# The experts of a decoder trunk as fp32 matmuls in four 32-column tiles, instead of three-part fp32r matmuls on the full array

### Which function is being tuned?

```python
D_MODEL = 1024
SEQ = 256
N_EXPERTS = 8
TOP_K = 2
D_FF_EXPERT = 3584
...
def moe_swiglu(h, router_w, w_gate, w_up, w_down):
    ...
    logits = (h @ router_w).astype(jnp.float32)
    top_val, top_idx = lax.top_k(logits, TOP_K)
    wts = jax.nn.softmax(top_val, axis=-1)
    gate = jnp.sum(jax.nn.one_hot(top_idx, N_EXPERTS, dtype=jnp.float32) * wts[..., None], axis=-2)

    def run(args):
        xc, gc = args
        a = jnp.einsum('nd,edf->nef', xc, w_gate)
        u = jnp.einsum('nd,edf->nef', xc, w_up)
        hid = jax.nn.silu(a) * u * gc[..., None].astype(xc.dtype)
        return jnp.einsum('nef,efd->nd', hid, w_down)
...
```

### What does the change do?

The eight experts no longer split their weights. TensorE multiplies fp32 by fp32 from the landed units, in 128x32 tiles: four matmuls of 256 columns each, one per 32 output partitions, follow one another, and each holds one group of 32 slots and one block of 256 hidden (or output) columns. There are 96 slots (three groups) for each expert and not 128, with further passes if an expert has more tokens. An expert has three steps of 1024 hidden columns and one of 512; in that last one gate and up share a round of tiles. The ring for the experts has 14 units, eight of them where w_hi and w_lo were. ScalarE keeps the SiLU and the copies of the transposed hidden values; VectorE keeps the product and adds the partial results of w_down into y_e. An expert's y_e is stored by 12 DMAs of SyncE and not by one of GpSimd. In the first pass all eight experts are written out on every engine. The last expert's result is spread to the tokens by 12 matmuls of 256 columns and not by 4 of 512. A 1 MB unit of weights is used by 24 matmuls of 256 columns in fp32, where it was 12 of 512 columns in fp32r.

```diff
-STEPS = D_E // 512
-CAPACITY = P
+STEPS = 4
+WIDE = 1024
+LANES = 32
+GROUPS = 3
+CAPACITY = GROUPS * LANES
+PASSES = -(-T // CAPACITY)
+SPREADS = ((0, 0, (0, 1, 2)), (0, 1, (3,)), (1, 1, (0, 1)), (1, 2, (2, 3)), (2, 2, (0,)), (2, 3, (1, 2, 3)))
...
-PER_EXPERT = 6 * STEPS
+PER_EXPERT = 42
+RING = 14
...
+            deep = mb("deep", [P, RING - RAW, UNIT])
+            pick = mb("pick", [P, 2, TT, CAPACITY])
+            gated = mb("gated", [P, TT, CAPACITY])
             x_rows = mb("x_rows", [P, D])
             y_back = mb("y_back", [P, TT, 2, D])
-            sel_hi = mb("sel_hi", [P, KC, P], F32R)
-            sel_lo = mb("sel_lo", [P, KC, P], F32R)
-            y_e = mb("y_e", [P, D])
-            e_silu = mb("e_silu", [P, 512])
-            e_hid = mb("e_hid", [P, 512])
-            eT_hi = mb("eT_hi", [P, 4, P], F32R)
-            eT_lo = mb("eT_lo", [P, 4, P], F32R)
+            sel = mb("sel", [P, KC, CAPACITY])
+            y_e = mb("y_e", [P, GROUPS * 256])
+            e_silu = mb("e_silu", [P, GROUPS * 256])
+            e_hid = mb("e_hid", [P, GROUPS * 256])
+            eT = mb("eT", [P, STEPS, 2 * GROUPS, P])
...
+        def ring(k):
+            n = k % RING
+            if n < RAW:
+                return raw[:, (MOE_U + n) % RAW, :]
+            m = n - RAW
+            if m < 2 * SPLIT:
+                m = (MOE_U + m // 2) % SPLIT + SPLIT * (m % 2)
+            return deep[:, m, :]
+        def each_expert(engine, half, body):
+            if half == 0:
+                for i in range(EXPERTS):
+                    body(i, half)
+            else:
+                body(0, half)
+                with engine.Fori(1, EXPERTS - 1) as i:
+                    body(i, half)
+                body(EXPERTS - 1, half)
+        def job(block, group):
+            q = GROUPS * block + group
+            return q % 4, q // 4
+        gate_end, up_end = (4, 12, 24, 34), (8, 16, 28, 36)
+        flat = psum[:, :, :].rearrange("p b c -> p (b c)")
+        GATE, UP, DOWN, TURN = 0, 1024, 2048, 3072
+        y_at = (0, 512, 256)
+        down_end = (20, 32, 42)
...
+            def load_ring(k, src, i, half):
                 first = isinstance(i, int) and i == 0
+                if not first or half or k >= RING:
+                    sp.wait_ge(ring_used, i * PER_EXPERT + (MOE_UNITS * half + k - RING + 1))
+                elif k < RAW:
+                    sp.wait_ge(lo_ready, MOE_U + k - RAW + 1)
+                else:
+                    sp.wait_ge(unit_used, MOE_U - SPLIT + min((k - RAW) // 2 + 1, SPLIT))
+                sp.dma_start(ring(k).rearrange("p (a b) -> p a b", a=src.shape[1]), src).then_inc(ring_landed[k % RING], 16)
...
+                k = 0
+                for j in range(STEPS + 1):
+                    if j < STEPS:
+                        for w in (eg, eu):
+                            for hf in range(4 if j < STEPS - 1 else 2):
+                                if j < STEPS - 1:
+                                    src = w[:, 2 * hf:2 * hf + 2, WIDE * j:WIDE * j + WIDE]
+                                else:
+                                    src = w[:, 4 * hf:4 * hf + 4, WIDE * j:D_E]
+                                load_ring(k, src, i, half)
+                                k += 1
                     if j:
-                        down(i, j - 1, base + 6 * j + 4, i)
-                    elif not first:
-                        down(i - 1, STEPS - 1, base + 4, i)
-                    if j == 4 and not last:
-                        sp.wait_ge(x_stored, 64 * (half + 1))
-                        sp.wait_ge(gather_done, i + (EXPERTS * half + 1))
-                        sp.dma_start(x_rows[:, :], x_sent[bass.ds(i * P + P, P), :]).then_inc(x_rows_landed, 16)
-            def expert_stream(half, start):
-                expert_units(start - 2, 0, half)
-                with sp.Fori(1, EXPERTS - 1) as i:
-                    expert_units(start - 2, i, half)
-                expert_units(start - 2, EXPERTS - 1, half, True)
-                for hf in range(2):
-                    r = 512 * (STEPS - 1) + 256 * hf
-                    load_unit(sp, start + MOE_UNITS - 2 + hf,
-                              moe_w_down[0, EXPERTS - 1, r:r + 256, :].rearrange("(k p) n -> p k n", p=P))
-            expert_stream(0, MOE_U)
+                        for hf in range(4 if j < STEPS else 2):
+                            r = WIDE * (j - 1) + 256 * hf
+                            load_ring(k, moe_w_down[0, bass.ds(i, 1), r:r + 256, :].rearrange("a (k p) n -> p (a k) n", p=P), i, half)
+                            k += 1
+                            if k == 18 and not first:
+                                store_y(i - 1, half)
+                            if k == 20 and not last:
+                                sp.wait_ge(x_stored, 64 * (half + 1))
+                                sp.wait_ge(gather_done, i + (EXPERTS * half + 1))
+                                sp.dma_start(x_rows[0:CAPACITY, :], x_sent[bass.ds(i * CAPACITY + CAPACITY, CAPACITY), :]).then_inc(x_rows_landed, 16)
...
+                def silu(i, j):
+                    n = s0 + j
+                    act.wait_ge(ring_used, i * PER_EXPERT + (MOE_UNITS * half + gate_end[j]))
+                    act.wait_ge(e_hid_ready, i * STEPS + (n + 1))
+                    if j < STEPS - 1:
+                        nc.scalar.activation(e_silu[:, :], flat[:, GATE:GATE + GROUPS * 256], ACT.Silu).then_inc(e_silu_ready, 1)
+                    else:
+                        nc.scalar.activation(e_silu[:, 0:256], flat[:, GATE:GATE + 256], ACT.Silu)
+                        nc.scalar.activation(e_silu[64:128, 256:512], flat[0:64, GATE + 512:GATE + 768], ACT.Silu).then_inc(e_silu_ready, 1)
+                def turned(i, j):
+                    act.wait_ge(e_T, i * STEPS + (s0 + j + 1))
+                    turns = 6 if j < STEPS - 1 else 3
+                    nc.scalar.activation(eT[:, j, 0:turns, :].rearrange("p g c -> p (g c)"), flat[:, TURN:TURN + P * turns], ACT.Copy).then_inc(eT_ready, 1)
...
+                def hidden(i, j):
+                    n = s0 + j
+                    dve.wait_ge(e_silu_ready, i * STEPS + (n + 2))
+                    dve.wait_ge(ring_used, i * PER_EXPERT + (MOE_UNITS * half + up_end[j]))
+                    if j or half or not isinstance(i, int) or i:
+                        dve.wait_ge(e_T, i * STEPS + n)
+                    if j < STEPS - 1:
+                        V.tensor_tensor(e_hid[:, :], e_silu[:, :], flat[:, UP:UP + GROUPS * 256], ALU.mult).then_inc(e_hid_ready, 1)
+                    else:
+                        V.tensor_tensor(e_hid[:, 0:256], e_silu[:, 0:256], flat[:, UP:UP + 256], ALU.mult)
+                        V.tensor_tensor(e_hid[64:128, 256:512], e_silu[64:128, 256:512], flat[64:128, GATE + 512:GATE + 768], ALU.mult).then_inc(e_hid_ready, 1)
+                def add_y(i, n):
+                    part = flat[:, DOWN:DOWN + GROUPS * 256]
+                    dve.wait_ge(ring_used, i * PER_EXPERT + (MOE_UNITS * half + down_end[n]))
+                    if n:
+                        dve.wait_ge(y_added, i * 3 + (3 * e0 + n + 1))
+                        V.tensor_tensor(y_e[:, :], y_e[:, :], part, ALU.add).then_inc(y_added, 1)
+                    else:
+                        if not isinstance(i, int) or i:
+                            dve.wait_ge(y_stored, i * (16 * 4 * GROUPS) + 16 * 4 * GROUPS * (EXPERTS - 1) * half)
+                        elif half:
+                            dve.wait_ge(scatter_done, half)
+                        V.tensor_copy(y_e[:, :], part).then_inc(y_added, 1)
...
+                def project(i, k, bank):
+                    for r in range(GROUPS):
+                        for hf in range(4):
+                            if r == 0:
+                                landed_at(i, k + hf)
+                            w = ring(k + hf).rearrange("p (a b) -> p a b", a=2)
+                            for c in range(2):
+                                kk = 2 * hf + c
+                                for t in range(4):
+                                    block, g = (4 * r + t) // GROUPS, (4 * r + t) % GROUPS
+                                    last = M.matmul(flat[LANES * t:LANES * t + LANES, bank + 256 * r:bank + 256 * r + 256],
+                                                    sel[:, kk, LANES * g:LANES * g + LANES], w[:, c, 256 * block:256 * block + 256],
+                                                    start=kk == 0, stop=kk == KC - 1)
+                            if r == GROUPS - 1:
+                                last.then_inc(ring_used, 1)
+                def project_rest(i, r, at, jobs):
+                    for hf in range(2):
+                        w = [ring(32 + 2 * n + hf).rearrange("p (a b) -> p a b", a=4) for n in range(2)]
+                        for n in range(2):
+                            if r == n:
```

(204 more changed lines are left out.)

322 lines of the change are left out of this document (142 added, 180 removed).

### Where does the old version spend its time?

The page is one execution under the profiler, slowest core; times in us unless marked ns, Lnnn a source line. Parts: engine busy times, 40 slices in busy tenths (PEclk is TensorE's granted clock), DMA queues, the critical chain, the costliest instruction groups (busy, mean ns, idle before and its releaser), DMA issues.

```text
span 1593.2 us, 22155 instructions
## 1 busy us (share of the span) xinstructions
PE 1542.9 (97%) x8572; PEld 1324.2 (83%) x8572; DVE 1181.8 (74%) x816; ACT 1023.5 (64%) x809; POOL 91.2 (6%) x104
## 2 busy tenths in 40 slices
PE   7999999999999999999999999999999999999995
PEld 6989789999899977887887887887887887887884
DVE  4555755454564666888888888888888888888895
ACT  4655553343575654777777777777777777777773
POOL 2110310000110032000000000000000000000200
PEclk9999999999999998999999999999999999999998
DMA  9664476545755355999999999999999999999992
GB/s 335 210 225 133 134 250 204 192 158 165 252 171 192 117 172 204 376 388 358 391 380 357 393 381 352 388 384 350 394 380 351 391 384 349 392 386 345 397 395 85
DMA packets 222196, 472.59 MB, mean 297 GB/s; under 512 B 7773, under 2 KB 61045, under 8 KB 222128
## 3 DMA queue, kind: packets, MB, share of 16 engines
q1 hardware_dynamic: 215408, 447.61, 77.4%
q0 software_dynamic: 6720, 24.06, 4.3%
HBM read 460.91 MB, written 11.01 MB: 296 GB/s over the span
## 4 chain that ended last, share of the span: by engine, by line
PE 89%; DVE 5%; ACT 3%; issue 1%; POOL 1%; DMA 0%; DVEq 0%; ACTq 0%; POOLq 0%
PE psum L271 28%; PE psum L273 28%; PE psum L272 27%; DVE w_lo L261 3%; PE psum L1601 2%; ACT w_hi L254 1%; POOL gates L467 1%; DVE hn L819 1%; ACT y_e L747 1%; PE psum L1303 0%; DMA gain<-in_norm_g 0%; PE psum L1541 0%; DVE xT_lo L827 0%; PE psum L1352 0%; ACT eT_hi L769 0%
## 5 line engine op out<-in xcount | busy, mean ns | idle before, releaser
L261 DVE TENSOR_TENSOR w_lo<-raw,w_hi 128x2048 fp32r<-128x2048 f32 (+1 forms) x424 | 965.1, 2283 | 238.4 <-ACT w_hi L254 237.2
L254 ACT ACTIVATE w_hi<-raw 128x2048 fp32r<-128x2048 f32 (+1 forms) x424 | 807.1, 1906 | 274.4 <-PE psum L273 262.4
L271 PE MATMUL psum<-w_hi,sel_hi 128*128 128x512 f32 x896 | 356.7, 398 | 9.4 <-DVE w_lo L261 7.1
L273 PE MATMUL psum<-w_hi,sel_lo 128*128 128x512 f32 x896 | 350.2, 391 | 0.0
L272 PE MATMUL psum<-w_lo,sel_hi 128*128 128x512 f32 x896 | 349.6, 390 | 0.0
L271 PE MATMUL psum<-xT_hi,w_hi 128*128 128x256 f32 (+1 forms) x800 | 227.1, 284 | 8.5 <-DVE xT_lo L827 8.5
L272 PE MATMUL psum<-xT_lo,w_hi 128*128 128x256 f32 (+1 forms) x800 | 224.8, 281 | 0.0
L273 PE MATMUL psum<-xT_hi,w_lo 128*128 128x256 f32 (+1 forms) x800 | 224.7, 281 | 0.0
L271 PEld LDWEIGHTS psum<-w_hi,sel_hi 128*128 128x128 f32 x896 | 168.6, 188 | 49.0 <-DVE w_lo L261 12.2
L273 PEld LDWEIGHTS psum<-w_hi,sel_lo 128*128 128x128 f32 x896 | 168.5, 188 | 36.2
L272 PEld LDWEIGHTS psum<-w_lo,sel_hi 128*128 128x128 f32 x896 | 168.9, 189 | 33.3
(11 more groups left out here) (281 smaller groups left out, 1325.8 us busy)
## 6 DMA issues: line engine op xcount, KB each, us to landing
raw<-in_moe_w_gate SPq DMA_DIRECT2D x112, 1024.0 KB, 7.0
raw<-in_moe_w_up SPq DMA_DIRECT2D x112, 1024.0 KB, 6.9
raw<-in_moe_w_down SPq DMA_DIRECT2D x112, 1024.0 KB, 7.1
raw<-in_w_in SPq DMA_DIRECT2D x36, 1024.0 KB, 6.2
raw<-in_ffn_w_gate SPq DMA_DIRECT2D x10, 1024.0 KB, 5.5
raw<-in_ffn_w_up SPq DMA_DIRECT2D x10, 1024.0 KB, 5.6
raw<-in_ffn_w_down SPq DMA_DIRECT2D x10, 1024.0 KB, 4.9
gates<-in_cmp_w POOLq DMA_DIRECT2D x4, 2048.0 KB, 12.8
```

The source lines that it names most:

```text
L254: nc.scalar.activation(w_hi[0:parts, u % SPLIT, 0:n], raw[0:parts, u % RAW, 0:n], ACT.Copy).then_inc(hi_ready, 1)
L261: nc.vector.tensor_tensor(w_lo[0:parts, u % SPLIT, 0:n], raw[0:parts, u % RAW, 0:n], w_hi[0:parts, u % SPLIT, 0:n].bitcast(F32), ALU.subtr ...
L271: nc.tensor.matmul(o, lhs[0], rhs[0], start=start, stop=False)
L273: return nc.tensor.matmul(o, lhs[1], rhs[0], start=False, stop=stop)
```

### What were the times without the change?

| what | value |
|---|---|
| median of 3 runs (lowest to highest) | 1594.37 us (1592.74 to 1595.0) |
| profiled execution: its own time, its span | 1594.88 us, 1593.2 us |
| TensorE busy | 1542.9 us, 97% of the span |
| VectorE, ScalarE busy | 1181.8 us, 1023.5 us |
| mean granted TensorE clock | 0.989 of full speed (2.4 GHz) |
| moved by DMA | 472.59 MB, mean 297 GB/s |

### Did it help?

The edit saved 3.0% of the run time.

| | median | lowest to highest | runs |
|---|---|---|---|
| kernel before | 1593.55 us | 1591.32 to 1595.0 | 4 |
| changed kernel | 1544.57 us | 1540.12 to 1550.99 | 4 |

The ratio is 0.9697, with a 95% interval of 0.966 to 0.9733: faster by 49 us. The profiled execution took 1550.99 us, the slowest of the four, over a span of 1549.1 us; against the span of before, 1593.2 us, that is 44.1 us.

A forecast was written before the change was run, and what follows sets the result against it. TensorE was taken to bound, DMA close behind. Matmuls 871 us, transposes 41 us and tile changes 5 us made 917 us against 965 us; less about 6 us for stalls and tail, the gain was 42 us: 1552 us, range 1520 to 1625 us.

The forecast's parts named there:

- The price of a matmul: TensorE in the experts: 0.116 us with filling and draining, steady pitch about 0.108 us; 8064 matmuls take 871 us.
- The sum for the experts: First selected tokens to scatter: matmuls 871 us, transposes 41 us, tile changes 5 us, 917 us against 965 us.
- 276 transposes: Transposes on TensorE in the experts, at 0.15 us each, adding 41 us.
- Stalls and a longer tail: Stalls where four units are wanted at once, and a wider scatter and adding in the tail: about 6 us.
- The splits: All splits go, w_lo at 2.28 us a unit; off the path except near the start, some 10 us, contained in the sum.
- The distance to DMA: Loads over the experts: 352 MB, 14 MB ahead, 855 us at 395 GB/s or 899 us at 376 GB/s, just under TensorE.
- The way to the other side: Issue or fetching holds the experts' sustained pitch to 0.125 us: experts 1060 us, time 1689 us; slower overall had 0.27.

### Why was the prediction right, and where a step of it was not?

The forecast was 1552 us in a range of 1520 to 1625 us; the kernel took 1544.57 us, 0.9697 of the time before (0.966 to 0.9733). The mechanism was the forecast one, a cheaper stream on TensorE. Some smaller steps were off, and on the time they partly cancel: the experts gained 7 us more than forecast (55 us against 48 us), and a late start, which was not forecast, took some of it back.

**The main cause.** TensorE sets the time of the experts before and after, and the change makes an expert's stream cheaper: 113.3 us instead of 120.2 us. A 1 MB unit of weights costs 24 matmuls of 0.108 us, 2.59 us, where it cost 12 of 0.227 us, 2.72 us; 0.13 us x 336 units = 44 us. That it is TensorE's stream and not the loads is shown by loading half of the bytes: 1543.49 us, unchanged. That it is the four tiles and not the missing splits is shown by fp32 on the full array, also without splits: 1818.76 us.

**Where the gain lies.** A unit is 12 x 512 = 6144 columns before and 24 x 256 = 6144 columns after, so the count of columns gains nothing. The gain is in the price of one column, 0.42 ns in the tiles and 0.44 ns in fp32r, 5% less. Why a column in fp32r is dearer, no run here shows. Splits and loads do not seem to be the reason: in a stretch without splits and with almost no DMA (a share of 0.09), fp32r matmuls of 512 columns still ran 0.233 us apart.

**It pays only written out.** With the six middle experts as a loop the changed kernel took 1580.66 us. Each of the five turns cost about 7.2 us (a gap of 5.0 to 5.4 us, then some 2 us at a granted clock of 0.53), in sum 36 us, so that only 13 us were left of the gain. The kernel before written out in the same way took 1596.33 us against 1595.49 us, no change. So neither part alone is the 49 us: the tiles as a loop give 13 us, writing out alone gives nothing, and both together give 49 us.

**The price of a matmul: right.** The prediction read it from one burst of 16 tiled matmuls elsewhere in the kernel, 0.116 us with filling and draining, and took 0.108 us for a steady stream. The stream of 8064 runs at 1.73 us for 16, which is 0.108 us. The Trainium skill, TensorEngine Tiling (Array Packing), section Tiling Modes, says that different tiles can execute weight loads and matmuls in parallel. The trace agrees: in four tiles a new record of 256 columns starts every 0.054 us, while a record of 512 columns on the full array took 0.429 us, four times as much for a column; and the weight load of 0.110 us ahead of each tiled record does not hold the stream up.

**The sum for the experts: right within 8 us.** 917 us were forecast; from the first expert matmul (620.0 us) to the end of the last (about 1529 us) it is 909 us, where it was 964 us. 5 of the 8 us are a miscount: the prediction had 276 transposes, and this stretch has 244. Stalls and a longer tail were put at 6 us; TensorE waited for a unit of weights once, 1.1 us, and the tail grew by 1.7 us.

**The splits: the wrong place.** The prediction had TensorE wait for splits near the start, some 10 us, and nowhere later. Up to 700 us TensorE of the kernel before waited for no split of a weight. Its waits for w_lo, the small part of the split weights, lie later, about 1 us in each expert (total, times, longest):

```profile
PE psum L271 <- DVE w_lo L261: 7.1, 14, 0.9
```

They are gone now, and with the 44 us of the cheaper stream they make up most of the 55 us that the experts gained.

**The start: a loss that was not forecast, and mostly one execution's.** In the profiled execution the experts began 9.6 us later (620.0 us instead of 610.4 us). 3.0 us of this had arisen ahead of the router, at a point that two executions of kernels with the old experts, one as a loop and one written out, reached 2.0 us apart. At the router its weights landed after 8.3 us instead of 2.9 us while the ring of 14 units was being filled at about 400 GB/s; TensorE stood idle for 4.7 us, and the 32 router matmuls took 7.0 us instead of 3.6 us at a granted clock of 0.50. But this was the slowest of the four executions of the changed kernel. In six other kernels that differ from it only in the expert part, the router's weights landed in 6.1 to 6.5 us and TensorE stood idle for 2.6 to 2.9 us. From the last addition ahead of the router to the first expert matmul they took 21.5 to 23.3 us, against 27.4 us here and 20.7 us in the kernel before (21.9 us when that was written out). So the full ring does delay the router's weights, by about 3 us, but little of it reaches the experts. The low clock does not come from this wait alone. From 600 to 605 us it was down as well in the kernel before, and in the kernel with a ring of 7 units, whose router weights landed in 2.8 us:

```profile
600.00:605.00 5.00, 4.86 (x23) 4.87 (x24) 1.27 (x6) 0.00 (x0) 0.00 (x0) 0.51 0.50 203
```
```profile
600.00:605.00 5.00, 5.00 (x25) 5.00 (x25) 0.80 (x3) 0.00 (x0) 0.00 (x0) 0.50 0.00 0
```

In spans of the two profiled executions: 964 - 909 = 55 us won, 9.6 us lost ahead, and 1.7 us behind (from the end of the last expert to the end of the kernel it is 20.1 us instead of 18.4 us, where the wider adding and scatter lie), which is 44 us. The medians are 49 us apart.

**The distance to DMA: wrong.** The prediction had the loads done in 855 us at 395 GB/s, or 899 us at 376 GB/s, under TensorE's 917 us. The length of the loading was right, the room under TensorE was not there. With a fifth of the columns left out, TensorE's stream got shorter and the time stayed at 1539.72 us. In that run the loads start again at 618.4 us, when the first unit has been used, 7 us after the first expert matmul (611.8 us). They last until about 1503 us, 885 us, and TensorE works on what landed last until 1518 us. That is a path of 906 us, against 909 us for TensorE's own stream with full columns. Only with both cut, the columns and half of the bytes, did the kernel take 1384.02 us.

**The way to the other side: it did not come.** The prediction feared that issuing and fetching two records and two weight loads for every 0.108 us, written out, would hold the pitch at 0.125 us. In straight order fetching costs nothing that shows: 2.65 MB of instructions in 162 packets, and the pitch is 0.108 us. It is the turn of a loop that costs, and the changed kernel has none in its first pass.

**What stays open.** Why the turn of the loop costs 5 us here and nothing in the kernel before. The gap has the same length with half of the weight traffic (25.9 us in five turns in both runs), so it is not queueing behind the weights. What differs is, among other things, the size of the body, about 1,100 TensorE instructions before and 4,100 after. From 700 to 1400 us the loop of the kernel before fetched 5 packets of instructions where the same kernel written out fetched 25; the loop of the changed kernel fetched 104 where its written-out form fetched 99. That points to fetching the start of the body anew at each turn. It fits the Trainium skill, Runtime: NRT & Kernel Launch, section Instruction fetch mechanics: instructions are streamed ahead in order, and a taken branch to a target outside of what is held forces a fetch before execution can go on. No run here changed the size of the body alone, so this is argued and not shown.

### What carries over to other kernels?

Do not price a stream on TensorE by its columns alone: here both forms had 6144 columns for a unit, and the gain was 5% in the measured price of a column. Take the pitch from any burst of the same form in the trace. Then look for what a faster stream meets next, since here the loads stood at the same height and a further cut on either side alone gave 1 to 5 us. Count for the loads also what lies ahead of the first and behind the last of them. When the work of an iteration is split into many short instructions, test the loop and the written-out form as two kernels: a turn was free with about 1,100 TensorE instructions in the body and cost 7 us with about 4,100. A ring must hold what one operation uses at once plus what lands meanwhile; with 7 units and four in use the kernel was 4% slower than before the change. And a start that comes late in one profiled execution is compared with other executions before it is put down to the change.

### What did the runs show of the hardware?

- The turn of a TensorE loop with a body of about 4,100 instructions: a gap of 5.0 to 5.4 us, and behind it a granted clock of 0.53 for the next 4 us, which costs another 1.9 us. I had expected neither. With a body of about 1,100 instructions there was no such gap.
- fp32 matmuls of 512 columns on the full array run at 0.859 us each in a stream; in four 32-column tiles, four matmuls of 256 columns take 0.43 us together. For the same unit of weights and 96 slots that is 3.44 us against 2.59 us. With 208 columns instead of 256 the four take 0.35 us.
- A small load (the router's weights) took 6.1 to 8.3 us instead of 2.8 to 2.9 us when issued while loads of 1 MB filled a ring of 14 units.
